# Attention in short pairs: where VectorE's shifts, ScalarE's exponential and TensorE's scores stand in each engine's order

## The chip, the cores and the metric

One core of one Trainium2 chip. The metric is the device time of one execution of the whole kernel in microseconds (us); the kernel before took 2964.59 us (median of 3 runs, 2961.39 to 2965.38).

## The reference

The kernel computes two transformer blocks in float32 on a sequence of 1024 tokens with 1024 features. Only the attention of the first block is touched by the change. It has 16 heads of width 64 in two groups of keys, and three branches per head, whose outputs are summed with gates:

```python
s_c = einsum(q, k_cmp);  p_c = masked_softmax(s_c, ...)      # compressed keys
imp = einsum('bghqn,nj->bgqj', p_c, overlap)                 # importance of each block of 64 keys
score = where(valid_b, imp + FORCE_BONUS * forced, NEG_INF)
_, idx = top_k(score, 8)                                      # 8 blocks are selected
p_s = masked_softmax(q @ k_selected)                          # selected branch
p_w = masked_softmax(q @ k_window)                            # window of 512 keys
o = g0 * (p_c @ v_cmp) + g1 * (p_s @ v_selected) + g2 * (p_w @ v_window)
```

## The kernel before

**Tiles and order.** Queries are taken in tiles of 128 (qt = 0 to 7), and for each tile and each of the two groups there is a segment of 8 heads. Two heads are a pair; pairs are numbered m = 0 to 63, four to a segment, so qt = m // 8. Pairs m < 32 (`PAIRS_SHORT`, qt 0 to 3, one to four key tiles) are *short*: their scores of one branch fit into one PSUM bank. This document calls head 2m the even and 2m+1 the odd head of pair m. Every engine has its own hand-written order of the loop over m; semaphores join them, and each engine goes through its own order strictly. The heads of pair m+2 (`ahead`) are prepared while pair m is transposed and multiplied with the values. In the lines, `where(n)` gives the place of head n, and "branch" 0 is the selected, 1 the window branch.

**What happens to a head n.** TensorE computes the scores of both branches (`pe_scores`, L891, matmuls L904 and L905; each waits until the scores two heads earlier have been shifted). VectorE adds the mask, stores the sum and takes the minimum (a *shift*, `dve_shift`, L1082). ScalarE takes the exponential and its sum (`act_exp`, L1000). VectorE takes the reciprocal of both sums (`dve_inverse`, L1095). POOL multiplies by it and by the gate (`pool_probs`, L1107). Two pairs later TensorE transposes the probabilities (`pe_turn`, L908: one *turn* is up to four 128x128 transposes into one of two PSUM banks, and it waits until ScalarE has copied what stood in that bank), ScalarE copies a turn to SBUF (`act_copy`, L1006), and TensorE multiplies with the values (`pe_use`, L922, L933). A pair has 1, 2, 3 or 4 turns for qt = 0, 1, 2, 3 (`batches_of(m)[0]`; the short pairs have one batch only). The output is written by ScalarE (`act_out_hi`) and its low part by VectorE (`dve_out_lo`, L1214), one pair later.

**Once in a segment.** At m = 0, 2, 6, 10, ... (`SCORED`) TensorE also transposes the gated compressed probabilities (L965) and computes compressed scores (L956); ScalarE copies them, POOL adds the mask, VectorE takes the minimum (`dve_cmp_min`, L1169), POOL subtracts it (L1127), and ScalarE takes the exponential at the end of its pair (L1030). One pair later (`SUMMED`) VectorE sums them (`dve_cmp_sum`, L1173) and POOL normalises and gates. At m = 1, 4, 8, 12, ... (`SELECTED`) VectorE selects blocks (`dve_select`, L1185 to L1192). At m = 0, 4, 8, ... ScalarE casts the queries of the next segment (L657) ahead of its copies, and VectorE takes their low part (`dve_queries_lo`, L662) at the end of the pair.

**The three orders that the change touches.** TensorE (`pe_attention`, L977): scores of the even head ahead, compressed work, all turns of the pair, scores of the odd head ahead, use. ScalarE (`act_attention`, L1051): copies of the pair, exponentials of the even head, output of the pair before, exponentials of the odd head. VectorE (`dve_attention`, L1229): two shifts of the even head, compressed work and selection, one shift of the odd head, reciprocal of the even head, the other shift, low output, reciprocal of the odd head, queries.

At m = 31 the head ahead is the first long one (n = 64). Its shift waits until all four turns of pair 31 are done, since its buffer overlaps those of the short heads (L1088 to L1090). The first turn of pair 32 that uses the third bank waits for the low output of pair 31 (L867).

Of the kernel before, what the change touches and what calls it, by code (L numbers as in the profile page):

```python
# [105 lines left out]
def build(nc, a, out):  # L106
# [686 lines left out]
    def batches_of(m):  # L793

        n = len(chunks_of(qt_of(m)))
        first = n if n <= 4 else (n + 1) // 2
        return [range(0, first)] + ([range(first, n)] if first < n else [])
# [15 lines left out]
    PAIRS_SHORT = N_SHORT // 2  # L813
# [73 lines left out]
    def waits_for_all(m):  # L887

        return m + 1 == PAIRS_SHORT

    def pe_scores(pe, n):  # L891

        s, qt, g, j = where(n)
        pe.wait_ge(q_lo, s + 1)
        for branch in range(2):
            if not short(n):
                pe.wait_ge(shifted, 2 * n - 1 + branch)
            elif n >= 2:
                pe.wait_ge(shifted, 2 * n - 3 + branch)
            lo, hi = (P * max(0, qt - 4) if branch else 0), P * qt + P  # L900
            for c in range(lo, hi, 512):
                end = min(c + 512, hi)
                out = scores_of(n, branch)[:, c - lo:end - lo]
                nc.tensor.matmul(out, QS[s % 2][:, j, :], KHD[g][:, branch, c:end], start=True, stop=False)  # L904
                last = nc.tensor.matmul(out, QS[s % 2][:, j, :], KLD[g][:, branch, c:end], start=False, stop=True)  # L905
            last.then_inc(s_done, 1)
# [61 lines left out]
    def pe_attention(pe):  # L968
        pe.wait_ge(k_hi, 4)
        pe.wait_ge(k_lo, 4)  # L970
        pe.wait_ge(evacuated, jobs_before(U_BR))
        pe_scores(pe, 0)
        pe_scores(pe, 1)
        pe_cmp_turn(pe, 0)
        pe_scores(pe, 2)
        pe_scores(pe, 3)
        for m in range(PAIRS_ALL):  # L977
            s, ahead = m // PAIRS, ahead_of(m)
            if ahead:
                pe_scores(pe, 2 * ahead)  # L980
            if m and len(batches_of(m - 1)) > 1:
                pe_use(pe, m - 1, batches_of(m - 1)[1])
            if next_seg(m, 2):
                pe_cmp_turn(pe, s + 1)
            if m in SCORED:
                pe_cmp_scores(pe, SCORED[m])
            b = batches_of(m)
            for i in b[0]:
                pe_turn(pe, m, i)
            if ahead and not waits_for_all(m):  # L990
                pe_scores(pe, 2 * ahead + 1)
            pe_use(pe, m, b[0])
            if ahead and waits_for_all(m):
                pe_scores(pe, 2 * ahead + 1)
            if len(b) > 1:
                for i in b[1]:
                    pe_turn(pe, m, i)
        pe_use(pe, PAIRS_ALL - 1, batches_of(PAIRS_ALL - 1)[-1])
# [43 lines left out]
    def act_attention(act):  # L1042
        for i in range(3):
            act.wait_ge(g1_out[i], 16 * g1_tiles(i))
        for n in range(4):
            if n == 2:
                act_cmp_copy(act, 0)
            act_exp(act, n, 0)
            act_exp(act, n, 1)
        act_split(act, U_BR + 1)  # L1050
        for m in range(PAIRS_ALL):  # L1051
            ahead, b = ahead_of(m), batches_of(m)
            if next_seg(m, 2):
                act_cmp_copy(act, next_seg(m, 2))
            if m in SCORED:
                act_cmp_scores(act, SCORED[m])
            if next_seg(m, 0):
                act_queries_hi(act, next_seg(m, 0))
            if ahead and len(b) > 1:
                act_exp(act, 2 * ahead, 0)  # L1060
            if m >= PAIRS_SHORT:
                act_out_hi(act, m - 1)
            for i in b[0]:
                act_copy(act, m, i)
            if ahead:
                if len(b) == 1:
                    act_exp(act, 2 * ahead, 0)
                act_exp(act, 2 * ahead, 1)
            if 0 < m < PAIRS_SHORT:
                act_out_hi(act, m - 1)  # L1070
            if ahead:
                act_exp(act, 2 * ahead + 1, 0)
                act_exp(act, 2 * ahead + 1, 1)
            if len(b) > 1:
                for i in b[1]:
                    if not dve_copies(b[1], i):
                        act_copy(act, m, i)
            if m in SCORED:
                act_cmp_exp(act, SCORED[m])
        act_out_hi(act, PAIRS_ALL - 1)  # L1080
# [140 lines left out]
    def dve_attention(dve):  # L1221
# [7 lines left out]
        for m in range(PAIRS_ALL):  # L1229
            ahead, b = ahead_of(m), batches_of(m)  # L1230
            if ahead:
                dve_shift(dve, 2 * ahead, 0)
                dve_shift(dve, 2 * ahead, 1)
            if m >= PAIRS_SHORT:
                dve_out_lo(dve, m - 1)
            if m in SUMMED:
# [4 lines left out]
                dve_select(dve, SELECTED[m])  # L1241
            if m >= PAIRS_SHORT and next_seg(m, 1):
                dve_queries_lo(dve, next_seg(m, 1))
            if ahead:
                dve_shift(dve, 2 * ahead + 1, 0)
                dve_inverse(dve, 2 * ahead)
                dve_shift(dve, 2 * ahead + 1, 1)
# [2385 lines left out]
```

## Time and profile before

| what | value |
|---|---|
| median of 3 runs | 2964.59 us |
| profiled execution, its own time | 2968.41 us |
| its span | 2966.6 us |
| TensorE matmul busy | 2901.7 us, 98% |
| VectorE busy | 2032.5 us, 69% |
| ScalarE busy | 1447.7 us, 49% |
| GpSimd (POOL) busy | 466.8 us, 16% |
| mean granted clock | 0.987 |

The attention of the first block runs from 472 to some 990 us, its short pairs to 669. The shares are means over the whole kernel, whose other stages are long matrix products; for this change the stage from 472 to 669 us must be read by itself. In the timelines PE is TensorE, ACT is ScalarE and DVE is VectorE; merged instructions have one row with their count, and a bracket tells how long the engine had been idle and what it waited for.

### The profile page before, as it was taken

The numbers are of one execution on the slowest core, as the hardware profiler recorded it, in microseconds if no ns is written. First come the engines' busy times: TensorE is split into PE (matmuls) and PEld (weight loads), VectorE is DVE, ScalarE is ACT, GpSimd is POOL, SyncE is SP. The second block draws the span as 40 slices with busy tenths as digits, with TensorE's granted clock in tenths as the row PEclk, the third lists the DMA queues.
The fourth block names the chain that finished last, engine by engine and source line by source line (L and its number), as shares of the span: only waits on it lengthen the run. The fifth ranks groups of instructions, "written<-read, shape, count | busy, mean of one in ns | idle before, by whom it ended". The sixth has DMA issues, their size and how long they took to land.

```text
span 2966.6 us, 42764 instructions
## 1 busy us (share of the span) xinstructions
PE 2901.7 (98%) x16282; PEld 2407.7 (81%) x16282; DVE 2032.5 (69%) x3369; ACT 1447.7 (49%) x2448; POOL 466.8 (16%) x764
## 2 busy tenths in 40 slices
PE   9999999899999999999999999999999999999998
PEld 6888888778998887888888888777888788878886
DVE  6653246766775348999989952375655877778888
ACT  4552125887776125445544431275742544444445
POOL 0110004765554120000000000262012000000000
PEclk9999997999999999999999999999999999999999
DMA  4222231000000511333334323001102244474422
GB/s 151 73 84 71 82 117 44 2 1 2 2 2 1 200 56 64 114 114 114 109 133 178 121 86 125 29 2 36 43 29 72 100 166 161 161 302 148 155 100 86
DMA packets 89017, 269.50 MB, mean 91 GB/s; under 512 B 10496, under 2 KB 13696, under 8 KB 88432
## 3 DMA queue, kind: packets, MB, share of 16 engines
q1 hardware_dynamic: 77840, 226.63, 21.5%
q0 software_dynamic: 10976, 40.15, 3.9%
q8 instruction: 131, 2.15, 0.3%
q14 instruction: 70, 0.57, 0.1%
HBM read 190.73 MB, written 70.25 MB: 88 GB/s over the span
## 4 chain that ended last, share of the span: by engine, by line
PE 88%; DVE 4%; ACT 4%; issue 2%; DMA 1%; POOL 0%; SPq 0%; ACTq 0%; DVEq 0%; POOLq 0%
PE PS L256 31%; PE PS L3243 23%; PE PS L3265 15%; PE PS L919 3%; PE PS L933 3%; PE PS L905 2%; PE PS L904 2%; PE PS L1563 1%; PE PS L1598 1%; PE PS L1585 1%; PE PS L956 1%; ACT P_SHORT L1003 1%; PE PS L280 1%; ACT PT L1013 1%; PE PS L947 1%
## 5 line engine op out<-in xcount | busy, mean ns | idle before, releaser
L228 DVE TENSOR_TENSOR WLO<-RAW,WHI 128x1024 fp32r<-128x1024 f32 x94 | 115.7, 1231 | 361.4 <-ACT WHI L223 360.7
L223 ACT CAST WHI<-RAW 128x1024 fp32r<-128x1024 f32 x94 | 98.4, 1048 | 531.2 <-PE PS L256 511.1
L256 PE MATMUL PS<-HLO,WHI 128*128 128x512 f32 x992 | 306.4, 390 | 0.0
L3265 PE MATMUL PS<-DXH,PWH 128*128 128x512 f32 x656 | 256.2, 391 | 3.7 <-DVE DXL L2618 3.7
L3265 PE MATMUL PS<-DXH,PWL 128*128 128x512 f32 x656 | 255.9, 390 | 0.0
L3265 PE MATMUL PS<-DXL,PWH 128*128 128x512 f32 x656 | 255.7, 390 | 0.0
L3243 PE MATMUL PS<-XSH_T,PWH 128*128 128x512 f32 x596 | 233.1, 391 | 5.3 <-DVE PWL L2394 2.4
L3243 PE MATMUL PS<-XSL_T,PWH 128*128 128x512 f32 x596 | 231.9, 389 | 0.0
L3243 PE MATMUL PS<-XSH_T,PWL 128*128 128x512 f32 x596 | 231.9, 389 | 0.0
L256 PEld LDWEIGHTS PS<-HLO,WHI 128*128 128x128 f32 x992 | 186.8, 188 | 39.2
L3243 PE MATMUL PS<-XSH_B,PWL 128*128 128x512 f32 x456 | 177.4, 389 | 0.0
L3243 PE MATMUL PS<-XSH_B,PWH 128*128 128x512 f32 x456 | 177.4, 389 | 0.0
L3243 PE MATMUL PS<-XSL_B,PWH 128*128 128x512 f32 x456 | 177.4, 389 | 0.0
L256 PE MATMUL PS<-HHI,WHI 128*128 128x512 f32 x512 | 160.7, 395 | 2.7 <-DVE WLO L228 2.7
L256 PE MATMUL PS<-HHI,WLO 128*128 128x512 f32 x512 | 158.1, 390 | 0.0
L2390 ACT CAST PWH<-WS_S 128x512 fp32r<-128x512 f32 x148 | 91.3, 617 | 129.2 <-PE PS L3243 115.8
L3265 PEld LDWEIGHTS PS<-DXH,PWH 128*128 128x128 f32 x656 | 123.6, 188 | 30.5 <-DVE DXL L2618 5.0
L3265 PEld LDWEIGHTS PS<-DXL,PWH 128*128 128x128 f32 x656 | 123.6, 188 | 25.7
L3265 PEld LDWEIGHTS PS<-DXH,PWL 128*128 128x128 f32 x656 | 123.4, 188 | 25.8
L904 PE MATMUL PS<-KHD,QS 128*128 128x512 f32 (+3 forms) x384 | 139.7, 370 | 3.3 <-DVE KF L388 2.2
L3243 PEld LDWEIGHTS PS<-XSH_T,PWH 128*128 128x128 f32 x596 | 111.9, 188 | 30.9 <-DVE PWL L2394 4.2
L1114 POOL TENSOR_SCALAR P_LONG<-P_LONG,HINV,GATE 128x640 f32<-128x640 f32 (+3 forms) x128 | 121.3, 961 | 94.4 <-DVE HINV L1097 93.7
(444 smaller groups left out, 7160.4 us busy)
## 6 DMA issues: line engine op xcount, KB each, us to landing
W<-in_w SPq DMA_DIRECT2D x61, 1024.0 KB, 6.4
RAW<-in_w SPq DMA_DIRECT2D x96, 512.0 KB, 3.3
hidden<-W SPq DMA_DIRECT2D x54, 512.0 KB, 2.7
DXR<-hidden_t SPq DMA_DIRECT2D x24, 1024.0 KB, 5.3
DXR<-hidden SPq DMA_DIRECT2D x18, 1024.0 KB, 5.1
hidden_t<-W SPq DMA_DIRECT2D x32, 512.0 KB, 3.9
hidden_t<-T SPq DMA_DIRECT2D x16, 512.0 KB, 3.1
X<-in_x SPq DMA_DIRECT2D x8, 512.0 KB, 8.2
```

Of the source, the lines that this page charges most:

```text
L223: nc.scalar.copy(WHI[:, slot, :], RAW[:, slot, :]).then_inc(w_hi, 1)
L228: nc.vector.tensor_tensor(WLO[:, slot, :], RAW[:, slot, :], WHI[:, slot, :].bitcast(F32), ALU.subtract).then_inc(w_lo, 1)
L256: last = nc.tensor.matmul(o[:, half], w[:, slot, cols], x(k)[:, half], start=(k == 0 and w is WHI and x is hi), stop=(done and k == kcs - ...
L280: last = nc.tensor.matmul(PAIR[(j + b) % 2][:, half], w[:, (u + b) % 2, cols], x[:, k, half], start=(k == 0 and w is WHI and x is hi), sto ...
L904: nc.tensor.matmul(out, QS[s % 2][:, j, :], KHD[g][:, branch, c:end], start=True, stop=False)
L905: last = nc.tensor.matmul(out, QS[s % 2][:, j, :], KLD[g][:, branch, c:end], start=False, stop=True)
L919: last = nc.tensor.transpose(turn_ps(c)[:, P * (2 * x + e):P * (2 * x + e) + P], src, IDENT[:, :])
L933: last = nc.tensor.matmul(out_ps(m)[half_of(e), :], (VS, VW)[branch][:, kt, g], PT[u % 8][:, 2 * x + e, :], start=False, stop=(u + 1 == us ...
L1114: nc.gpsimd.tensor_scalar(p, p, HINV[:, n % 8, branch:branch + 1], GATE[:, qt, col:col + 1], ALU.mult, ALU.mult).then_inc(p_done, 1)
L2390: nc.scalar.copy(c.pwh[n % 4][:, :], c.raw_of(n)).then_inc(pw_hi, 1)
L3243: last = nc.tensor.matmul(c.banks[q % 2][b], wt[n % 4][:, cols], xt[x][:, k, :], start=(opens and k == 0 and xt is c.xsh and wt is c.pwh), ...
L3265: last = nc.tensor.matmul(DOWN_BANK(i, p), wt[:, cols], xt[:, k, :], start=(opens and k == 0 and wt is d.pwh(n) and xt is d.xh[r]), stop=( ...
```

## The change

VectorE, in short pairs: all four shifts of the two heads ahead come first, then the reciprocal of the even head, and only then the compressed minimum, the sum and the selection; low output and reciprocal of the odd head follow as before. ScalarE, in short pairs of three and four turns (m = 16 to 31): the exponential of branch 0 of the even head ahead stands between the second and the third copy. TensorE, in pairs m = 16 to 29: the odd head's scores of branch 0 stand between the second and third turn, those of branch 1 after the turns. Pairs from m = 32 on keep their orders. No instruction is added or left out.

```diff
--- before.py
+++ after.py
@@ -888,11 +888,11 @@
 
         return m + 1 == PAIRS_SHORT
 
-    def pe_scores(pe, n):
+    def pe_scores(pe, n, branches=(0, 1)):
 
         s, qt, g, j = where(n)
         pe.wait_ge(q_lo, s + 1)
-        for branch in range(2):
+        for branch in branches:
             if not short(n):
                 pe.wait_ge(shifted, 2 * n - 1 + branch)
             elif n >= 2:
@@ -985,9 +985,14 @@
             if m in SCORED:
                 pe_cmp_scores(pe, SCORED[m])
             b = batches_of(m)
+            between = ahead and m < PAIRS_SHORT and not waits_for_all(m)
             for i in b[0]:
+                if between and i == 2:
+                    pe_scores(pe, 2 * ahead + 1, (0,))
                 pe_turn(pe, m, i)
-            if ahead and not waits_for_all(m):
+            if between:
+                pe_scores(pe, 2 * ahead + 1, (1,) if len(b[0]) > 2 else (0, 1))
+            elif ahead and not waits_for_all(m):
                 pe_scores(pe, 2 * ahead + 1)
             pe_use(pe, m, b[0])
             if ahead and waits_for_all(m):
@@ -1061,9 +1066,11 @@
             if m >= PAIRS_SHORT:
                 act_out_hi(act, m - 1)
             for i in b[0]:
+                if ahead and len(b) == 1 and i == 2:
+                    act_exp(act, 2 * ahead, 0)
                 act_copy(act, m, i)
             if ahead:
-                if len(b) == 1:
+                if len(b) == 1 and len(b[0]) <= 2:
                     act_exp(act, 2 * ahead, 0)
                 act_exp(act, 2 * ahead, 1)
             if 0 < m < PAIRS_SHORT:
@@ -1231,6 +1238,10 @@
             if ahead:
                 dve_shift(dve, 2 * ahead, 0)
                 dve_shift(dve, 2 * ahead, 1)
+                if m < PAIRS_SHORT:
+                    dve_shift(dve, 2 * ahead + 1, 0)
+                    dve_shift(dve, 2 * ahead + 1, 1)
+                    dve_inverse(dve, 2 * ahead)
             if m >= PAIRS_SHORT:
                 dve_out_lo(dve, m - 1)
             if m in SUMMED:
@@ -1241,7 +1252,7 @@
                 dve_select(dve, SELECTED[m])
             if m >= PAIRS_SHORT and next_seg(m, 1):
                 dve_queries_lo(dve, next_seg(m, 1))
-            if ahead:
+            if ahead and m >= PAIRS_SHORT:
                 dve_shift(dve, 2 * ahead + 1, 0)
                 dve_inverse(dve, 2 * ahead)
                 dve_shift(dve, 2 * ahead + 1, 1)
```

## Rows read from the trace of the kernel before

**Rows 1.** Windows: length; busy PE, PEld, DVE, ACT, POOL (xcount); clock; DMA share; GB/s.
```profile
472.00:506.00 34.00, 32.53 (x174) 30.07 (x176) 19.99 (x97) 23.82 (x76) 21.38 (x35) 0.50 0.09 32
...
557.00:657.00 100.00, 91.27 (x875) 76.41 (x874) 65.50 (x221) 85.26 (x214) 67.24 (x83) 0.98 0.01 2
...
669.00:990.00 321.00, 315.99 (x3055) 280.97 (x3055) 204.45 (x512) 222.28 (x474) 160.98 (x176) 0.99 0.07 26
```

**Rows 2.** Waits in 556 to 656 us: total, times, longest.
```profile
PE PS L919 <- ACT PT L1013: 7.8, 13, 2.3
```

**Rows 3.** Timeline of TensorE, pair m=27: start, duration, instruction, [idle <- releaser].
```profile
630.66 1.03 PE L919 MATMUL PS<-IDENT,P_SHORT 128*128 128x128 f32 x8
...
631.93 1.14 PE L919 MATMUL PS<-IDENT,P_SHORT 128*128 128x128 f32 x8 [0.24 <-ACT PT L1013]
...
633.94 0.44 PE L947 MATMUL PS<-PCT,VCZ 128*64 128x128 f32 x4
...
637.09 1.04 PE L919 MATMUL PS<-IDENT,P_SHORT 128*128 128x128 f32 x8
```

**Rows 4.** Timeline of ScalarE, the same pair.
```profile
631.29 1.08 ACT L1013 COPY PT<-PS 128x512 f32<-128x512 f32 x2 [0.22 <-PE PS L919]
...
633.60 0.73 ACT L1003 ACTIVATE P_SHORT<-P_SHORT,HMIN 128x512 f32<-128x512 f32 x1
```

**Rows 5.** Timeline of VectorE, m=8 and the first shift of m=9.
```profile
520.91 1.03 DVE L1185 TENSOR_REDUCE IMPC<-EC 128x64 f32<-128x512 f32 x1
...
523.31 0.42 DVE L1092 CUSTOM_DVE_ANT_0 P_SHORT<-PS,MSEL 128x256 f32<-128x256 f32 x1
...
524.99 0.17 DVE L1097 RECIPROCAL HINV<-HSUM 128x2 f32<-128x2 f32 x1 [0.21 <-ACT P_SHORT L1003]
...
526.44 0.42 DVE L1092 CUSTOM_DVE_ANT_0 P_SHORT<-PS,MSEL 128x256 f32<-128x256 f32 x1
```

**Rows 6.** Timeline of ScalarE, the same stretch.
```profile
522.68 0.49 ACT L1003 ACTIVATE P_SHORT<-P_SHORT,HMIN 128x256 f32<-128x256 f32 x1
...
524.37 0.49 ACT L1003 ACTIVATE P_SHORT<-P_SHORT,HMIN 128x256 f32<-128x256 f32 x1
...
526.90 0.51 ACT L1003 ACTIVATE P_SHORT<-P_SHORT,HMIN 128x256 f32<-128x256 f32 x1 [0.85 <-DVE HMIN L1092]
```

**Rows 7.** Timelines of ScalarE and POOL, m=10.
```profile
532.30 0.49 ACT L1003 ACTIVATE P_SHORT<-P_SHORT,HMIN 128x256 f32<-128x256 f32 x1
...
532.87 1.04 POOL L1127 TENSOR_TENSOR EC<-EC,CMIN 128x512 f32<-128x512 f32 x1 [0.80 <-DVE CMIN L1169]
...
534.22 0.62 ACT L1030 ACTIVATE EC<-EC 128x512 f32<-128x512 f32 x1
```

**Rows 8.** Timelines of VectorE, ScalarE and TensorE, m=1 and the start of m=2.
```profile
487.19 0.68 DVE L1173 TENSOR_REDUCE CSUM<-EC 128x8 f32<-128x512 f32 x1
...
487.50 0.39 ACT L1003 ACTIVATE P_SHORT<-P_SHORT,HMIN 128x128 f32<-128x128 f32 x1
...
490.68 1.12 PE L965 MATMUL PS<-IDENT,PCG 128*128 128x128 f32 x4 [1.04 <-POOL PCG L1137]
```

**Rows 9.** Timelines of ScalarE (m=20) and TensorE (m=21).
```profile
586.78 0.61 ACT L1003 ACTIVATE P_SHORT<-P_SHORT,HMIN 128x384 f32<-128x384 f32 x1
...
588.78 1.03 PE L919 MATMUL PS<-IDENT,P_SHORT 128*128 128x128 f32 x8
```

**Rows 10.** Timelines of ScalarE and TensorE, m=31 and m=32.
```profile
661.20 0.83 ACT L1003 ACTIVATE P_LONG<-P_LONG,HMIN 128x640 f32<-128x640 f32 x1 [0.42 <-DVE HMIN L1092]
...
662.20 0.50 PE L904 MATMUL PS<-KHD,QS 128*128 128x512 f32 x1
...
668.73 1.54 PE L919 MATMUL PS<-IDENT,P_LONG 128*128 128x128 f32 x6 [3.00 <-DVE HLO L1217]
```

**Rows 11.** Timeline of POOL, beside the stretch of rows 5.
```profile
525.25 2.12 POOL L1114 TENSOR_SCALAR P_SHORT<-P_SHORT,HINV,GATE 128x256 f32<-128x256 f32 x2 [0.23 <-DVE HINV L1097]
...
529.73 1.09 POOL L1114 TENSOR_SCALAR P_SHORT<-P_SHORT,HINV,GATE 128x256 f32<-128x256 f32 x2 [0.34 <-DVE HINV L1097]
```

## The prediction

> **What bounds the stage now.** Start with the busy times by stage. In the short pairs of one to four key tiles TensorE is busy 91 of 100 us in the later part and runs at half clock in the first 34 us [rows 1]. "Busy" hides small gaps, so next come the waits: in the pairs of three and four tiles the transposes wait 13 times for ScalarE's copy of an earlier bank, 7.8 us in all [rows 2]. That is the largest visible stall, and its causes are two: a bank is free only when its last transposes are copied, and ScalarE comes late after a long cast.
>
> The timeline of one pair of four tiles (m=27) shows the rhythm [rows 3]: two turns (four transposes each, 0.45) at 630.66, the third at 631.93, where 0.90 would do without a wait, so 0.37 lost. From there two turns and the odd head's scores take 2.01, so the scores 1.10, and the next pair's turns begin 6.43 after the first. ScalarE, with two copies in 1.08 and an exponential in 0.73 [rows 4], is busy 85 of 100 us [rows 1]. So here TensorE sets the pace and ScalarE has some 0.8 per pair to spare. With two tiles it is otherwise. At m=8 VectorE does the block selection from 520.91 to 523.31, directly after two shifts, then the rest and the low part of the next queries, and shifts the next head only at 526.44 [rows 5]. ScalarE waits 0.85 for that shift [rows 6] and everything behind it follows. VectorE is "69% busy" and still the bound there.
>
> **The change, part by part.** No instruction is added or removed, no DMA is moved; SP's and POOL's queues keep their order. Only waits move.
>
> A. *Scores between turns*, in the 14 pairs m=16 to 29. At m=18 and 22 only the second turn waits (for ScalarE's copy of the compressed scores), which gains nothing; twelve are left. One branch of the scores is half of 1.10, 0.55 with four tiles and 0.44 with three, and it is put where TensorE stands for 0.37 or more [rows 3]. The pair then takes 6.43 - 0.37 = 6.06: 0.37 saved. The third turn then asks for a copy started at most 0.8 after the first turn; it starts at 0.63, so it fits. Where the wait is longer (2.3 at most) a whole branch is saved, 0.44 or 0.55; where ScalarE sets the pace (m=23, 24) its own idle between copies, 0.5, comes on top. Twelve such at 0.33 to 0.55 give **-5.0**. The ceiling is the whole 7.8 [rows 2].
>
> B. *The inverse first, selection after it.* Until now the selection followed the first two shifts at once and ran while ScalarE was casting and copying. Now it stands behind the inverse of the even head, which waits for that head's second exponential. At m=8 this starts at 522.68 [rows 6]; an inverse comes 0.62 after the start of such an exponential (524.37 to 524.99, [rows 5, 6]), so at 523.30. VectorE stands idle from about 521.65, when its four shifts are done. From the inverse to the next head's shift is 0.20 + 2.40 (selection) + 0.55 (low output; an estimate from what stands between 523.31 and 524.99 beside two shifts) + 1.45 (inverse and queries) = 4.6, so the shift starts at 527.9 and not at 526.44: +1.46. TensorE's next scores wait for the same shift, so nothing hides it. The same working at m=4 gives +1.5 and at m=12 +1.2: together **+4.2**.
>
> C. *The minimum of the compressed scores after the inverse.* At m=10 POOL stood 0.80 for it, subtracted from 532.87 for 1.04, and ScalarE began its compressed exponential at 534.22 without a wait [rows 7]. Now the minimum must wait for the exponential of 532.30: inverse 532.92, minimum 533.12, POOL 533.9 to 534.95, ScalarE at 535.0: +0.75. ScalarE has no idle behind it up to the next use of its copies. By the same working +0.3 at m=6 and 14, +0.6 at m=18 and nothing at m=2, 22 and 26, where ScalarE arrives later or has time to spare. **+1.9**. The sum of the exponentials, moved likewise, and POOL's gates and probabilities behind it come some 2 us later, but are wanted a pair later: nothing, with 0.3 to 2 us of cover; without it the delay is paid once a group of four pairs.
>
> D. *The start, m=0 and 1.* The minimum at m=0 holds ScalarE back by 0.5, and at m=1 the sum (487.19) must follow the inverse after the exponential of 487.50, itself 0.3 later: 488.48. POOL's gate and TensorE's transposes of it, which already wait 1.04 at 490.68 [rows 8], move by the same **+1.3**. ScalarE's wait for the odd head's shift in m=1 disappears, but TensorE at half clock [rows 1] is slower than ScalarE there, so that returns nothing.
>
> E. *The exponential between copies meets the late shift.* In the pair after a selection, copies three and four are queued behind an exponential whose shift B has delayed. m=20: exponential 586.78, inverse near 587.4, next shift 592.05, exponential finished near 593.3, copy usable 0.64 later, 593.9. TensorE (turns from 588.6 instead of 588.78, [rows 9]) wants it at 592.05: 1.87 of idle. With four tiles (m=25, 29): the inverse is 4.36 after the first turn, the next shift 8.96, which is 2.75 into a pair that began 6.2 later. Its result takes 0.7 (0.46 with two tiles [rows 5, 6], and 0.11 for each further tile, the step between the exponentials of [rows 4, 6]), ScalarE wanted it at 1.6, and TensorE has 1.0 of slack: 0.84 each. At m=17 ScalarE is ahead, 0.26. **+3.8**.
>
> F. *The last short pair (m=31).* Its exponential belongs to the first long head, whose shift must wait for all four turns; it starts at 661.20 [rows 10]. Copies three and four were ahead of it and are now behind: 661.20 + 0.83 + 0.64 = 662.67 for the third, and the use ends at 663.7, where the next scores began at 662.20. This is the chain to the output that TensorE awaits for 3.0 us at 668.73. **+1.45**.
>
> Sum: -5.0 + 4.2 + 1.9 + 1.3 + 3.8 + 1.45 = **+7.6 us**. Behind the attention nothing gives it back: TensorE is busy 316 of 321 us after it [rows 1].
>
> A rule to weigh in B: POOL's probabilities now start with the same inverse as the selection. Two POOL operations took 1.09 alone and 2.12 beside VectorE's query subtraction, which runs before the shift of 526.44 [rows 5, 11], which is one engine held by the other. The Trainium skill (SBUF — State Buffer, "Who interferes with whom") says that a VectorE instruction with two SBUF inputs and a GpSimd one that reads SBUF exclude each other and the second waits in full. By that rule the rows agree, and the selection's two small additions could wait behind POOL in the four-tile pairs; taking the end of the POOL pair, about 0.24 each at m=24 and 28, it would make the sum +8.1. I leave it at +7.6.
>
> **The times.** The profiled execution took 2968.4 us (span 2966.6), 3.8 above the median of 2964.6. The sum is made against it, 2976.0, and on the median it gives 2972.2.
>
> **Rivals.**
> 1. *Faster: the waits of B to F are hidden.* If the selection and minimum lie under ScalarE's own lateness, only A is left, -5.0, and shifts that come earlier may clear the rest of the 7.8 [rows 2]; halfway is -6.4, 2958.2. For it: ScalarE is busy 85 us of 100 [rows 1], and its lateness could be the longer. Against: at m=8 ScalarE itself waits for VectorE, and a VectorE held 1.6 us longer cannot be hidden. It decides at the first shift of the pair after a selection: if that is no later than 3.5 us after the exponential, this rival holds. Chance 0.08.
> 2. *Partly absorbed.* ScalarE or VectorE catches up in the pairs with compressed scores, where TensorE has 2.2 us of its own work. If half of B and E is returned (-4.0) the rest is +3.6, 2968.2. Chance 0.27.
> 3. *The clock.* The first 34 us of the stage run at half clock, and over the pairs of three and four tiles the mean is 0.98, some 3.4 us at half clock in 100 [rows 1]; they come after the longest wait, of 2.3 us [rows 2]. B, D and E open gaps of 1.5 to 2 us in five places. If two of them cost one such stretch of 3.4 us (1.7 us lost each), the sum is +11, 2975.6. The Trainium skill (TensorE: Matmul & The Clock Gate, "HAM oscillation") tells of the same: pauses between bursts bring the clock down again. Chance 0.10.
>
> The forecast itself has 0.55. A measurement of this kernel can tell about 0.2%, 5.9 us. Faster by more than that needs nearly the whole of rival 1: 0.04. Within it lie rival 2, the rest of rival 1, and the lower edge of the forecast, whose terms B and E are each uncertain by a third (2.5 us together): 0.34. Slower: 0.62. The range reaches from most of rival 2 to rival 3: 2963 to 2978.
>
> **What would show it.** A: the third turn starts about 1.45 after the first, with a score matmul between. B: a gap of 1.5 us ahead of the reciprocal at m=4, 8, 12, with the selection after it, and the next shift 4.6 after the inverse. C: POOL's subtraction after the reciprocal. D: the compressed transposes in m=2 wait over 2 us. E: waits of PV matmuls (L933) for copies in m=21, 25, 29. F: copies after the 128x640 exponential. I am wrong if the next shift after a selection is not later, or if the stage from 472 to 669 is not longer.

## The result and the profile after

| | before | after |
|---|---|---|
| median | 2965.91 us (6 runs, 2961.39 to 2968.75) | 2978.53 us (6 runs, 2976.33 to 2980.15) |
| profiled execution, its own time | 2968.41 us | 2979.62 us |
| its span | 2966.6 us | 2977.8 us |
| mean granted clock | 0.987 | 0.989 |

The ratio is 1.0045, 95% interval 1.0036 to 1.0055: slower, by 12.6 us between the medians, where the forecast was +7.6 and 2972.2, with a range up to 2978. The direction was right; the size was short by 5.0. The median of before is 2965.91 here and was 2964.59 when the forecast was made, so 1.3 us of the distance between 2978.53 and 2972.2 are the reference's own.

**Where.** The same stretches of the changed kernel as in [rows 1] (windows: length; busy PE, PEld, DVE, ACT, POOL; clock; DMA share; GB/s):

```profile
472.00:506.00 34.00, 25.79 (x180) 22.68 (x180) 20.23 (x94) 24.16 (x80) 21.70 (x35) 0.75 0.09 32
506.00:557.00 51.00, 43.03 (x359) 37.60 (x360) 34.62 (x148) 38.17 (x119) 36.10 (x56) 0.87 0.01 1
557.00:657.00 100.00, 91.25 (x870) 75.20 (x868) 69.32 (x235) 85.37 (x222) 67.32 (x85) 0.98 0.01 2
...
669.00:990.00 321.00, 309.79 (x3040) 275.86 (x3041) 206.43 (x527) 227.08 (x489) 165.07 (x180) 0.99 0.04 16
```

The first surprise stands in the clock column. The first 34 us are partly at full clock (0.75, before 0.50), and the next 51, which had 1.00 before, have 0.87. The busy column has hardly moved in the third window (91.25, before 91.27): it does not show an exchange of one kind of stall for another.

A better ruler than fixed windows is the kernel's own rhythm: TensorE transposes the compressed probabilities (L965) at m = 0, 2, 6, 10, and so on. The table gives the time from one such start to the next, in us, in the timelines of TensorE; "to 0" is the time from the stage's first score matmul to the transposes of m=0, and "32" stands for the first transposes of P_LONG. "Half" is how long TensorE was at half clock from the stage's start to 557 us. The rows "again" are one more execution of the same kernel (e11 and e12 below).

| kernel | to 0 | 0-2 | 2-6 | 6-10 | 10-14 | 14-18 | 18-22 | 22-26 | 26-30 | 30-32 | sum | half |
|---|---|---|---|---|---|---|---|---|---|---|---|---|
| before | 1.73 | 16.65 | 18.99 | 17.94 | 18.54 | 24.31 | 23.59 | 27.60 | 27.53 | 19.55 | 196.43 | 34.1 |
| before, again | 0.91 | 15.65 | 18.28 | 17.92 | 18.55 | 24.17 | 23.57 | 27.62 | 27.51 | 19.53 | 193.71 | 10.2 |
| after | 0.92 | 16.72 | 20.22 | 21.96 | 20.35 | 24.15 | 24.68 | 27.65 | 26.74 | 23.19 | 206.58 | 30.7 |
| after, again | 1.73 | 17.97 | 20.05 | 21.78 | 20.36 | 24.16 | 24.69 | 27.66 | 26.73 | 23.17 | 208.30 | 37.5 |

From 10-14 on the two executions of one kernel agree within 0.02 but for one place (24.31 and 24.17); ahead of that the clock makes them differ. So stretches are compared between executions with the same start: after with before again (both at full clock for the first 10 us), after again with before (both at half clock from the start). The first pair is not quite even: the first half-clock stretch of after is then 17.1 us long, where before again has 3.4 and 6.8 us. After minus before again is +12.87 in the stage and 13.81 in the time of the execution (2979.62 and 2965.81); after again minus before is +11.87 and 10.89 (2979.30 and 2968.41). So the loss is in the stage, and what lies outside it is 1 us either way.

**Term A**, pair m=27, in the timelines of TensorE and ScalarE, beside [rows 3, 4]:

```profile
638.11 1.03 PE L919 MATMUL PS<-IDENT,P_SHORT 128*128 128x128 f32 x8
638.90 0.48 PE L904 MATMUL PS<-KHD,QS 128*128 128x512 f32 x1
...
639.47 1.15 PE L919 MATMUL PS<-IDENT,P_SHORT 128*128 128x128 f32 x8
...
639.79 0.74 ACT L1008 ACTIVATE P_SHORT<-P_SHORT,HMIN 128x512 f32<-128x512 f32 x1
...
644.18 1.04 PE L919 MATMUL PS<-IDENT,P_SHORT 128*128 128x128 f32 x8
```

One branch of the scores stands between the turns, the third turn follows 1.36 after the first without a wait, and the pair takes 644.18 - 638.11 = 6.07 (before 6.43, forecast 6.06). ScalarE's exponential stands between its copies.

**Term B**, m=8 and the start of m=9, in the timelines of VectorE, ScalarE and TensorE, beside [rows 5, 6]:

```profile
526.95 0.17 DVE L1104 RECIPROCAL HINV<-HSUM 128x2 f32<-128x2 f32 x1 [1.62 <-ACT P_SHORT L1008]
527.03 1.06 DVE L1192 TENSOR_REDUCE IMPC<-EC 128x64 f32<-128x512 f32 x1
...
529.50 0.59 DVE L1224 TENSOR_TENSOR HLO<-PS,O_HI 64x128 fp32r<-64x128 f32 x2
...
530.24 0.44 PE L947 MATMUL PS<-PCT,VCZ 128*64 128x128 f32 x4 [1.61 <-DVE HLO L1224]
...
531.57 0.42 DVE L1099 CUSTOM_DVE_ANT_0 P_SHORT<-PS,MSEL 128x256 f32<-128x256 f32 x1
...
532.03 0.51 ACT L1008 ACTIVATE P_SHORT<-P_SHORT,HMIN 128x256 f32<-128x256 f32 x1 [2.33 <-DVE HMIN L1099]
532.14 0.35 PE L904 MATMUL PS<-KHD,QS 128*128 128x256 f32 x1 [0.60 <-DVE HMIN L1099]
```

VectorE stands idle for 1.62 until the reciprocal may start, then selects, and the next shift comes 531.57 - 526.95 = 4.62 later (forecast 4.6). ScalarE waits 2.33 for it (0.85 before, and 0.85 + 1.46 = 2.31 by the forecast). The line that the forecast did not have is TensorE at 530.24: it waits 1.61 for the low output that is queued behind the selection. It does not add to the term, since the wait at 532.14 follows on the same path.

**Terms C and D**, m=10 and m=1, beside [rows 7, 8]:

```profile
490.56 1.12 PE L965 MATMUL PS<-IDENT,PCG 128*128 128x128 f32 x4 [2.56 <-POOL PCG L1144]
...
538.13 0.67 DVE L1176 TENSOR_REDUCE CMIN<-EC 128x8 f32<-128x512 f32 x1
...
538.87 1.04 POOL L1134 TENSOR_TENSOR EC<-EC,CMIN 128x512 f32<-128x512 f32 x1 [1.68 <-DVE CMIN L1176]
...
539.95 0.63 ACT L1035 ACTIVATE EC<-EC 128x512 f32<-128x512 f32 x1 [0.50 <-POOL EC L1134]
```

The transposes of m=2 wait 2.56 for POOL's gate (1.04 before), POOL waits 1.68 for the minimum (0.80), and ScalarE's compressed exponential now waits for POOL.

**Term E**, in the timeline of TensorE, m=21, 25 and 29:

```profile
600.29 0.66 PE L933 MATMUL PS<-PT,VW 128*64 128x128 f32 x8 [1.53 <-ACT PT L1018]
...
627.45 1.15 PE L933 MATMUL PS<-PT,VW 128*64 128x128 f32 x16 [1.04 <-ACT PT L1018]
...
655.23 1.15 PE L933 MATMUL PS<-PT,VW 128*64 128x128 f32 x16 [0.67 <-ACT PT L1018]
```

These are the waits of PV matmuls for a copy, where the forecast put them. The waits of TensorE in 563 to 663 us, the same stretch of the kernel as 556 to 656 before, tell the exchange: total, times, longest, against [rows 2].

```profile
PE PS L919 <- ACT PT L1018: 4.5, 6, 2.0
PE PS L933 <- ACT PT L1018: 3.4, 4, 1.5
```

Of 7.8 us of waits of transposes 4.5 are left, 2.0 of it in one wait near the window's start, and 3.4 of waits of PV matmuls have come. The two totals are almost the same (7.9), as the busy column says.

**The last short pair**, in the timelines of all engines, beside [rows 10]:

```profile
667.72 0.82 DVE L1099 CUSTOM_DVE_ANT_0 P_LONG<-PS,MSEL 128x640 f32<-128x640 f32 x1 [4.57 <-PE PS L919]
...
668.59 0.83 ACT L1008 ACTIVATE P_LONG<-P_LONG,HMIN 128x640 f32<-128x640 f32 x1 [1.75 <-DVE HMIN L1099]
...
669.42 1.05 ACT L1018 COPY PT<-PS 128x512 f32<-128x512 f32 x2
...
670.03 1.15 PE L933 MATMUL PS<-PT,VW 128*64 128x128 f32 x16 [1.24 <-ACT PT L1018]
...
672.81 0.82 DVE L1099 CUSTOM_DVE_ANT_0 P_LONG<-PS,MASK_W 128x640 f32<-128x640 f32 x1
...
673.63 0.67 DVE L1180 TENSOR_REDUCE CSUM<-EC 128x8 f32<-128x512 f32 x1
674.33 0.20 DVE L1181 RECIPROCAL CINV<-CSUM 128x8 f32<-128x8 f32 x1
...
674.61 1.04 POOL L1140 TENSOR_TENSOR EC<-EC,CINV 128x512 f32<-128x512 f32 x1 [11.24 <-DVE CINV L1181]
...
676.77 3.44 POOL L1121 TENSOR_SCALAR P_LONG<-P_LONG,HINV,GATE 128x640 f32<-128x640 f32 x4
...
679.50 2.80 PE L919 MATMUL PS<-IDENT,P_LONG 128*128 128x128 f32 x12 [4.89 <-POOL P_LONG L1121]
```

The three lines from 668.59 on are term F: copies behind the long exponential, and PV waits 1.24. The rest is new. The sum of the compressed exponentials (L1180) stood directly behind the even head's shifts before, 1.50 after the first of them began (660.33 and 661.83), and now stands behind all four, 5.91 after it (667.72 and 673.63). POOL does its gate (1.04, then L1144) ahead of the probabilities in its own order, so the probabilities of P_LONG are late, and TensorE waits 4.89 for them, where it waited 3.00 for the low output. The same shift and the sum before, in the timeline of VectorE:

```profile
660.33 0.82 DVE L1092 CUSTOM_DVE_ANT_0 P_LONG<-PS,MSEL 128x640 f32<-128x640 f32 x1 [4.57 <-PE PS L919]
...
661.83 0.68 DVE L1173 TENSOR_REDUCE CSUM<-EC 128x8 f32<-128x512 f32 x1
```

### The profile page after: what moved, and what is told of

The parts are those of the page before. It is cut to its first block, busy times and chain, and to the rows that moved or that the text cites. A ratio compares the mean times of both kernels' runs of the same rounds, so it can differ in the third digit from the quotient of the medians.

```text
span 2977.8 us, 42778 instructions
## 1 busy us (share of the span) xinstructions
PE 2897.2 (97%) x16282; PEld 2401.5 (81%) x16282; DVE 2033.8 (68%) x3369; ACT 1446.2 (49%) x2448; POOL 466.6 (16%) x764
## 4 chain that ended last, share of the span: by engine, by line
PE 86%; DVE 5%; ACT 4%; issue 3%; POOL 1%; DMA 1%; SPq 0%; ACTq 0%; DVEq 0%; POOLq 0%
PE PS L256 30%; PE PS L3254 23%; PE PS L3276 15%; PE PS L919 3%; PE PS L933 3%; PE PS L905 2%; PE PS L904 2%; ACT P_SHORT L1008 1%; PE PS L1574 1%; PE PS L1596 1%; PE PS L1609 1%; ACT PT L1018 1%; PE PS L956 1%; PE PS L280 1%; PE PS L342 1%
## 5 line engine op out<-in xcount | busy, mean ns | idle before, releaser
L1008 ACT ACTIVATE P_LONG<-P_LONG,HMIN 128x640 f32<-128x640 f32 (+3 forms) x128 | 116.8, 915 | 40.5 <-DVE HMIN L1099 39.7
```

The source lines that it names most:

```text
L1008: nc.scalar.activation(p, p, ACT.Exp, scale=-1.0, bias=HMIN[:, n % 8, branch:branch + 1], accum_out=HSUM[:, n % 8, branch:branch + 1]).the ...
```

## The experiments

All ratios are to the kernel before on the same chip. The segment table of all kernels stands first; the sections refer to it. Up to m=15 the orders of TensorE and ScalarE are those of before in every kernel, so there after, after again, e2, e3 and e9 are the same program.

| kernel | to 0 | 0-2 | 2-6 | 6-10 | 10-14 | 14-18 | 18-22 | 22-26 | 26-30 | 30-32 | sum | half |
|---|---|---|---|---|---|---|---|---|---|---|---|---|
| e1 TensorE and ScalarE new | 0.91 | 15.64 | 19.00 | 17.93 | 18.54 | 22.74 | 22.96 | 26.37 | 25.73 | 21.06 | 190.88 | 17.1 |
| e6 TensorE new alone | 1.53 | 16.65 | 18.73 | 17.93 | 18.55 | 22.49 | 23.28 | 27.23 | 26.42 | 19.54 | 192.35 | 27.3 |
| e5 e1, pair 31 old | 1.27 | 16.66 | 19.01 | 17.94 | 18.55 | 22.75 | 22.98 | 26.39 | 25.73 | 19.54 | 190.82 | 30.7 |
| e2 VectorE new alone | 1.74 | 17.97 | 20.05 | 19.90 | 20.38 | 24.46 | 23.98 | 27.74 | 27.47 | 21.40 | 205.09 | 30.7 |
| e3 after, pair 31 old | 0.92 | 18.17 | 20.18 | 21.96 | 20.38 | 24.14 | 24.69 | 27.63 | 26.73 | 19.81 | 204.61 | 41.0 |
| e9 after, pair 31 old on VectorE | 1.18 | 17.97 | 20.44 | 19.92 | 23.03 | 24.18 | 24.70 | 27.64 | 26.75 | 21.33 | 207.14 | 47.8 |
| e4 all compressed work first | 0.91 | 15.67 | 19.69 | 17.75 | 18.18 | 23.25 | 23.50 | 26.80 | 25.99 | 23.13 | 194.87 | 17.1 |
| e7 selection first | 1.74 | 17.97 | 18.60 | 18.46 | 19.32 | 23.42 | 23.92 | 26.77 | 26.09 | 23.17 | 199.46 | 27.3 |
| e8 minimum and sum first | 1.71 | 16.84 | 20.33 | 19.21 | 19.50 | 24.00 | 24.12 | 27.64 | 26.67 | 23.10 | 203.12 | 34.1 |
| e10 selection first, m=4, 8 | 1.74 | 17.97 | 18.64 | 18.44 | 20.33 | 24.13 | 24.70 | 27.63 | 26.73 | 23.17 | 203.48 | 27.3 |

**e1: TensorE's and ScalarE's orders new, VectorE's as before.** Against the changed kernel:

```diff
                 dve_shift(dve, 2 * ahead, 1)
-                if m < PAIRS_SHORT:
-                    dve_shift(dve, 2 * ahead + 1, 0)
-                    dve_shift(dve, 2 * ahead + 1, 1)
-                    dve_inverse(dve, 2 * ahead)
...
-            if ahead and m >= PAIRS_SHORT:
+            if ahead:
```

> TensorE's and ScalarE's new orders with VectorE's order of before. Theory 'VectorE's deferral is the loss': the filled turns save 5.0 us, the last short pair costs 1.5 (its copies stand behind the first long exponential), so about -3.5 us against before (ratio 0.9988), and no wait of TensorE for a copy above 1 us in m=21, 25, 29. Rival 'the exponential between copies is the loss': slower than before by 3 us or more (1.001 or above).

Measured: 0.9992, interval 0.9983 to 1.0001 (median 2963.30). The ratio rules out the rival, but does not by itself tell the theory from no change; the segments do. From m=14 to m=30 it takes 97.80 where before again takes 102.87: -5.07, and at 30-32 it loses 1.53. Term A is -5.0 as forecast, and ScalarE's half of term F is +1.5.

**e2: VectorE's order new, the others as before.** The lines above the other way round, added to the kernel before.

> VectorE's new order alone. Theory: terms B (4.2), C (1.9), D (1.3) and the later sum at m=31 (1.9) stay and part of E (2), so +9 to +11 us against before (1.003 to 1.0037). Rival 'the exponential between copies is the loss': less than +4 us (below 1.0014).

Measured: 1.0038, interval 1.0026 to 1.0050 (median 2977.41). The loss is VectorE's order. But the 2 us of E that were expected in it are not there: TensorE and ScalarE as before do not lose at m=25 and 29 (27.74 and 27.47 against 27.62 and 27.51), so term E needs the other orders too, and 30-32 still loses 21.40 - 19.53 = 1.87, without any change on ScalarE.

**e3: the changed kernel, with pair 31 as before on VectorE and ScalarE.**

```diff
-                if ahead and len(b) == 1 and i == 2:
+                if ahead and len(b) == 1 and i == 2 and not waits_for_all(m):
...
-                if len(b) == 1 and len(b[0]) <= 2:
+                if len(b) == 1 and (len(b[0]) <= 2 or waits_for_all(m)):
...
-                if m < PAIRS_SHORT:
+                if m + 1 < PAIRS_SHORT:
...
-            if ahead and m >= PAIRS_SHORT:
+            if ahead and m + 1 >= PAIRS_SHORT:
```

> The changed kernel, but pair 31 keeps the orders of before on VectorE and ScalarE. Theory: the boundary costs 3.4 us (1.5 by the exponential between copies, 1.9 because the sum, POOL's gate and then POOL's probabilities of the first long pair come later and are wanted at once), so 3.4 us faster than the changed kernel: +9 against before (1.0031). Rival 'only the exponential counts there': 1.5 us faster than the changed kernel, +11. Rival 'the clock makes up for it': no difference from the changed kernel, +12.6 (1.0042).

Measured: 1.0031, interval 1.0019 to 1.0043 (median 2975.52). The intervals of this ratio and of that of after overlap, so here too the segments decide: 30-32 takes 19.81, so 3.4 of the 3.66 us that the boundary cost are back.

**e4: sum, minimum and selection between the four shifts and the reciprocal.**

```diff
                     dve_shift(dve, 2 * ahead + 1, 1)
-                    dve_inverse(dve, 2 * ahead)
...
                 dve_select(dve, SELECTED[m])
+            if ahead and m < PAIRS_SHORT:
+                dve_inverse(dve, 2 * ahead)
```

> The changed kernel with sum, minimum and selection between the four shifts and the reciprocal of the even head. Theory 'the wait of the reciprocal ahead of the selection is the loss': B falls from 4.2 to about 0, C to 0, D to 0.5, E to below 1, and 3 us at m=31 stay, less the 5.0 of the filled turns: -1 to +2 us against before (0.9997 to 1.0007). Rival 'four shifts ahead of the selection are too many': still +6 us or more (1.002).

Measured: 1.0005, interval 0.9996 to 1.0014 (median 2967.88). 6-10 and 10-14 are even shorter than before (17.75 and 18.18), and only 2-6 is longer (19.69 against 19.00 of e1, whose clock was alike), so with one and two tiles the four shifts ahead cost next to nothing together (72.20 up to m=14 against 72.02 of e1); it is the place of the work behind the reciprocal that costs. With three and four tiles they cost 1.74 (99.54 in 14 to 30 against 97.80 of e1): the fourth shift waits for the odd head's last scores, 1.24 at m=24, and the selection is behind it. At the boundary it loses as much as the full change (23.13). In its timelines of VectorE and TensorE, m=24 and the boundary:

```profile
608.19 0.69 DVE L1099 CUSTOM_DVE_ANT_0 P_SHORT<-PS,MASK_W 128x512 f32<-128x512 f32 x1 [1.24 <-PE PS L905]
...
608.81 1.09 DVE L1192 TENSOR_REDUCE IMPC<-EC 128x64 f32<-128x512 f32 x1
...
660.14 0.82 DVE L1099 CUSTOM_DVE_ANT_0 P_LONG<-PS,MASK_W 128x640 f32<-128x640 f32 x1
...
660.89 0.68 DVE L1180 TENSOR_REDUCE CSUM<-EC 128x8 f32<-128x512 f32 x1
...
666.78 2.79 PE L919 MATMUL PS<-IDENT,P_LONG 128*128 128x128 f32 x12 [4.85 <-POOL P_LONG L1121]
```

The sum is ahead of the reciprocal here, and TensorE waits 4.85 all the same. So at m=31 it is the place behind the odd head's shifts that is dear, not the place behind the reciprocal.

**e5: e1 with ScalarE's pair 31 as before.** The first two changes of e3, on e1.

> TensorE's new order and ScalarE's new order in m=16 to 30; pair 31 and VectorE as before. Theory: it drops the 1.5 us that the exponential between copies costs at m=31, so 1.5 us below the kernel with both orders of TensorE and ScalarE (-2.7 against before): about -4.2 us, ratio 0.9986. Rival 'the wait for the low output at the boundary hides it': the same as that kernel, 0.9992.

Measured: 0.9990, interval 0.9981 to 0.9999 (median 2962.49). 30-32 is 19.54, as before. This is the best version found: some 3 us faster by the ratio, less than a measurement of this kernel can surely tell from no change. Its stage is 190.82 against 193.71 of before again and 196.43 of before.

**e6: scores between turns alone.** e1 without the change on ScalarE.

```diff
-                if ahead and len(b) == 1 and i == 2:
-                    act_exp(act, 2 * ahead, 0)
...
-                if len(b) == 1 and len(b[0]) <= 2:
+                if len(b) == 1:
```

> Scores between turns alone, ScalarE and VectorE as before. Theory: the filled waits of TensorE give nearly all of term A: -4 to -5 us (0.9985). Rival 'ScalarE's exponential between copies earns it': 0 to -1.5 us (above 0.9995).

Measured: 0.9994, interval 0.9985 to 1.0003 (median 2963.28); the ratio does not decide between the two. The segments do: 99.42 in 14 to 30, so -3.45 against before again, which lies between the theory (-4 to -5) and the rival (0 to -1.5), and is 1.6 less than e1's -5.07. The exponential between the copies has a gain of its own, mostly with four tiles (27.23 to 26.37, 26.42 to 25.73).

**e7: selection ahead of the reciprocal, minimum and sum behind it.**

```diff
-                    dve_inverse(dve, 2 * ahead)
+                    if m not in SELECTED or m in SUMMED:
+                        dve_inverse(dve, 2 * ahead)
...
                 dve_select(dve, SELECTED[m])
+            if ahead and m < PAIRS_SHORT and m in SELECTED and m not in SUMMED:
+                dve_inverse(dve, 2 * ahead)
```

> The changed kernel with the selection of m=4, 8, ..., 28 ahead of the reciprocal, minimum and sum behind it. Theory: B (4.2) and E (3.8) go, so 8 us below the changed kernel: +4.6 against before (1.0016). Rival 'minimum and sum are the loss': less than 4 us below the changed kernel (above 1.0029).

At m=1, which is in both lists, the selection stays behind the reciprocal. Measured: 1.0014, interval 1.0005 to 1.0023 (median 2969.57), so the rival is out. The place of the selection alone is about two thirds of the loss (1.0045 to 1.0014), with what goes with it: this kernel has no second half-clock stretch.

**e8: minimum and sum ahead of the reciprocal, selection behind it.**

```diff
-                    dve_inverse(dve, 2 * ahead)
...
                 dve_cmp_min(dve, SCORED[m])
+            if ahead and m < PAIRS_SHORT:
+                dve_inverse(dve, 2 * ahead)
```

> The changed kernel with minimum and sum ahead of the reciprocal, the selection behind it. Theory: C (1.9), D (about 0.8) and part of the boundary (0.5 of 1.9) go: 3 us below the changed kernel, +9.5 against before (1.0032). Rival 'minimum and sum are the loss': 6 us or more below the changed kernel (below 1.0022).

Measured: 1.0039, interval 1.0025 to 1.0053 (median 2974.22). 10-14 divides cleanly: before again 18.55, e7 19.32 (+0.77, the minimum; forecast 0.75), e8 19.50 (+0.95, the selection), after 20.35 (+1.80, both). Term D goes almost whole (0-2 takes 16.84, before 16.65). The 0.5 expected at the boundary does not come back: 30-32 takes 23.10, since at m=31 the sum is behind the odd head's shifts here too.

**e9: the changed kernel, with VectorE's pair 31 as before.** The last two changes of e3 alone.

> The changed kernel with VectorE's order of before at pair 31 alone (sum and reciprocal of the coarse row ahead of the odd head's shift); TensorE and ScalarE as changed. Theory: at pair 31 the pairs ahead come one at a time, so GpSimd's gate and probabilities of P_LONG have no cover and their 1.9 us goes; ratio to before 1.0036 (about +10.7 us), first transposes of P_LONG at about 204.7 us after the stage's first matmul, against 206.6 for the full change, and VectorE's wait on the coarse reciprocal gone. Rival: the place of the sum doesn't matter and the boundary is long for TensorE's and ScalarE's order alone; ratio 1.0042 (about +12.6 us).

Measured: 1.0037, interval 1.0023 to 1.0051 (median 2977.41), which holds both ratios. The stage sum came out at 207.14 and not at 204.7, for a reason outside pair 31: TensorE ran at half clock for 3.4 us from 520.9 and for 10.2 us from 531.1, and 10-14 takes 23.03 and not 20.35. The boundary by itself is as the theory has it, 21.33 against 23.19: -1.86. In its timelines of VectorE, POOL and TensorE:

```profile
670.98 0.68 DVE L1180 TENSOR_REDUCE CSUM<-EC 128x8 f32<-128x512 f32 x1
...
671.98 1.04 POOL L1140 TENSOR_TENSOR EC<-EC,CINV 128x512 f32<-128x512 f32 x1 [6.83 <-DVE CINV L1181]
...
679.40 2.82 PE L919 MATMUL PS<-IDENT,P_LONG 128*128 128x128 f32 x12 [2.99 <-DVE HLO L1224]
```

POOL waits 6.83 for the reciprocal of the sum, much as in before (7.43), not 11.24, and TensorE waits for the low output again, 2.99. The edit also puts the odd head's shifts of pair 31 back in their old order. That the sum is what counts is read from POOL: in the changed kernel it waits for the sum until 674.61, and its gates and probabilities follow from there without a gap.

**e10: selection ahead of the reciprocals at m=4 and 8 only.** As e4's diff, with `if m not in (4, 8)` and `if m in (4, 8)`.

> The changed kernel with the selection ahead of the reciprocals at pairs 4 and 8 only, behind them elsewhere. Theory: the two selections cost 3 us as such, and TensorE's idle time there lets its clock fall a second time and its output copies wait, some 2 us more; ratio to before 1.0026 (about +7.6 us), and the stretch from pair 6 to pair 10 falls from 22.0 to about 18.5 us. Rival: the clock falls there whatever VectorE's order; ratio 1.0032 (about +9.6 us), and that stretch stays near 20.

Measured: 1.0030, interval 1.0018 to 1.0042 (median 2975.76), between the two, a little nearer the rival's. 6-10 fell from 21.96 to 18.44, as the theory said, and there is no second half-clock stretch. The total cannot choose: its median is 2.8 us below that of after, its stage 3.1 and 4.8 us below those of after and after again, and the interval is 3.6 us wide on either side. That the two selections cost their own 3 us and some 2 us of clock is shown by the segments, not by the ratio.

**e11 and e12: before and after, profiled once more.**

> The kernel before, looked at once more. Theory: whether TensorE is at full clock for the stage's first 10 us differs from one execution to the next of the same kernel; the half-clock stretch from the start is anywhere from 17 to 34 us, and pair 6 comes between 35 and 38 us after the stage's first matmul. Rival: the length of the stretch belongs to the kernel; it is 34 us again.

> The changed kernel, looked at once more. Theory: a second half-clock stretch of 13 to 14 us begins near the selections of pairs 4 and 8 in this execution too, and the first transposes of P_LONG come within 2 us of 206.6 us after the stage's first matmul. Rival: the second stretch was chance; it is missing or 3.4 us long, and the stage is some 2 us shorter.

Measured: 2965.81 and 2979.30 us. e11, in windows cut at its clock's steps (columns as above):

```profile
472.80:482.80 10.00, 7.05 (x64) 6.46 (x64) 4.95 (x27) 9.69 (x27) 5.95 (x10) 0.99 0.20 66
482.80:486.20 3.40, 3.40 (x23) 2.85 (x22) 2.66 (x12) 2.43 (x9) 3.35 (x5) 0.51 0.30 119
486.20:489.60 3.40, 0.88 (x8) 0.74 (x7) 2.10 (x6) 0.84 (x5) 2.46 (x3) 0.99 0.00 0
489.60:496.40 6.80, 6.80 (x40) 6.61 (x38) 3.28 (x20) 3.82 (x13) 3.71 (x7) 0.50 0.00 0
```

10.2 us at half clock here, 34.1 in the first profile of the same kernel, and the stage is 2.72 shorter. Both the theory's bounds and the rival's 34 us missed: the half clock was 10.2 us where I had expected 17 to 34, and m=6 came at 34.84 after the first matmul where I had 35 to 38. What holds is that it differs from one execution to the next. So the first profile of before was at the long end of what this stage takes, and the forecast's sum was made against it. e12 had a second half-clock stretch again, 10.2 us from 509.5 where I had expected 13 to 14, and its stage was 1.7 longer than that of after. Such windows of the first profile of the changed kernel:

```profile
482.80:499.90 17.10, 14.34 (x77) 12.85 (x76) 10.88 (x44) 8.23 (x30) 11.33 (x17) 0.50 0.07 26
499.90:506.70 6.80, 5.17 (x50) 3.97 (x48) 4.59 (x23) 6.04 (x23) 5.12 (x10) 0.99 0.00 1
506.70:520.40 13.70, 13.13 (x72) 12.04 (x71) 8.21 (x38) 7.87 (x26) 8.16 (x14) 0.50 0.01 2
```

## Why the prediction was right in direction and short in size

| term | forecast | measured | from |
|---|---|---|---|
| A | -5.0 | -5.07 | e1 less before again, 14 to 30 |
| B | +4.2 | +3.9 | m=4: 20.05 (after again) less 18.64 (e10); m=8: 19.90 (e2) less 18.44 (e10); m=12: 20.33 (e10) less 19.32 (e7) |
| D | +1.3 | +1.07 and +1.32 | 0-2, after less before again, after again less before |
| C, m=2 to 10 | +1.05 | +1.65 | m=2 and 6: 18.64 and 18.44 (e10) less before again; m=10: e7, +0.77 |
| C and E, 14 to 30 | +4.7 | +5.42 | after less e1: 103.22 - 97.80 |
| F, ScalarE's half | +1.45 | +1.53 | e1, 30-32 |
| sum at pair 31 | 0 | +1.86 | after less e9, 30-32; e2 gives 1.87 |
| second half-clock stretch | 0 (rival 3) | +2.06 and +1.88 | 6-10, after and after again less e2, whose own stretch is 3.4 us |

With D at 1.07 the column of measured terms gives 12.4, against 12.87 for the stage; the rest is not assigned. D's 1.32 is the cleaner of its two numbers, with both executions at half clock throughout 0-2. The terms of B and C up to m=14 are net of the 0.2 to 0.4 that the four shifts alone bring in 6-10 and 10-14 (e4).

**A was right**, and its size to 0.1, but its cause was only two thirds what I said: scores between turns give 3.45, and the exponential between the copies gives 1.6. But for 0.5 of ScalarE's idle at m=23 and 24, I had ScalarE's edit down for losses alone (E and F).

**B, D and F were right**, B step by step: 4.62 from the reciprocal to the next shift, 2.33 of wait on ScalarE.

**E** was right in its place. The waits are 1.53, 1.04 and 0.67 where I had 1.87, 0.84 and 0.84. e2, without it, shows that it needs the other engines' new orders. The 5.42 of C and E in 14 to 30 divide further: 3.02 are the selection behind the reciprocal (after less e7, 103.22 - 100.20), 0.66 minimum and sum (e7 less e4), and 1.74 come with the four shifts already, before anything stands behind a reciprocal (e4 less e1). So the late selection cost less than my 3.8, and the four shifts, which I had not priced, made up for it: that E and C together came near is in part luck. **C** was up to 0.6 too small in the pairs to m=10: m=6 cost 0.52 and not 0.3, and m=2, said to cost nothing, up to 0.36 (the two executions differ in clock there).

**The step that failed** is the last of C: the sum, gates and probabilities "are wanted a pair later: nothing, with 0.3 to 2 us of cover". That holds for the short pairs. At m=31 the next shifts do not run two pairs ahead: they wait for all turns of pair 31, the scores come one head at a time, and the four shifts span 667.72 to 673.6. The sum behind them starts 4.4 later after the first shift than before (5.91 against 1.50), POOL's gate and then P_LONG's probabilities behind it, and TensorE is there already: 1.9 of it reaches TensorE. I had priced F for ScalarE's queue, and had written "without it the delay is paid once a group of four pairs", but had not put VectorE's queue through the one pair whose shifts wait differently. e2, e4 and e9 show this term from three sides: 1.87 with VectorE's order alone, no gain from the place ahead of the reciprocal, and 1.86 back with the place ahead of the odd head's shifts.

**The second term that was missing** is the clock. Rival 3 had the mechanism, with two stretches of 3.4 us that cost 1.7 us each, and a chance of 0.10. The stretch is longer, 13.7 us from 506.7 (10.2 us in the second execution), and cost 2.1 and 1.9 in 6-10. The five executions that are one program up to m=15 bear this out: with the long stretch 6-10 takes 21.96, 21.78 and 21.96 (after, after again, e3), with 3.4 us at half clock it takes 19.90 and 19.92 (e2, from 511.2, and e9). Of the six executions of kernels with the selection behind the reciprocal at m=4 and 8 (after twice, e2, e3, e8, e9) five had a half-clock stretch that began between 505 and 557 us; of the other eight none had. e10 took only these two selections away, and it was gone, in one execution. What exactly brings the clock down stays open: TensorE was busy for 5.17 of the 6.8 us ahead of the fall in after, and for 5.29 of 6.8 in the like place of e10 (500.2 to 507.0), where it did not fall. The forecast had the sum and the rival as alternatives; they came together. The median of +12.6 is beyond even rival 3's +11 because both missing terms are in it; with either alone it would have been in the range, which it leaves by 0.5.

**Rivals 1 and 2.** Nothing of B was hidden or returned: 10-14 and 18-22, where TensorE has compressed work of its own, lose 1.80 and 1.11. Rival 1's test, the next shift no later than 3.5 us after the exponential, fails at m=8: the exponential starts at 526.33, the shift 5.24 later.

**The rule weighed in B.** The rows agree with it. POOL's probabilities and the selection's additions now meet in the pairs of four tiles. In the timelines of VectorE and POOL, m=8 and m=28:

```profile
528.38 0.18 DVE L1195 TENSOR_TENSOR IMP<-IMP,IMPC 128x15 f32<-128x15 f32 x1
...
648.86 1.52 POOL L1121 TENSOR_SCALAR P_SHORT<-P_SHORT,HINV,GATE 128x512 f32<-128x512 f32 x2 [0.28 <-DVE HINV L1104]
...
650.02 0.38 DVE L1195 TENSOR_TENSOR IMP<-IMP,IMPC 128x15 f32<-128x15 f32 x1
```

The same instruction takes 0.18 alone and 0.38 at m=24 and 28, 0.20 more each; it ends at 650.40, and POOL's two end at 650.38. It also takes 0.35 at m=20, which the forecast did not have. The Trainium skill (SBUF — State Buffer, "Who interferes with whom") would have made it 0.24 each by my estimate; I left it out of the sum. At most it is 0.4 to 0.6 of the 0.7 that C and E came out too small; no run separates how much of it reached TensorE.

## What to carry to other kernels

When an instruction is moved behind another in an engine's order, work the move through for the pair, head or tile where the wait of that other instruction is of another kind: the last of a stage, or the first of the next. Cover of "a pair" found in the steady state says nothing there. Keep work that waits for nothing (selection, sums, minima) ahead of what waits for another engine. And take two profiles of the kernel before: if a stage's clock differs between them, compare only stretches with the same start, by events of the kernel and not by fixed windows.

## What the runs showed of the hardware

- TensorE's clock at the start of the stage differs from one execution to the next of the same kernel: half clock for 34.1 or for 10.2 us before 557 us, and 2.72 us in the length of the stage, 2.6 us in the time of the execution (2968.41 and 2965.81). There half clock costs about 0.11 us per us ((196.43 - 193.71) / (34.1 - 10.2)); in e9, where the stretch lies in the segment from m=10 to 14, 10.2 us cost 2.65 (23.03 against 20.38).
- In e8 TensorE was busy 4.51 of 6.8 us (518.5 to 525.3) and its clock stayed at full; in after it was busy 5.17 of 6.8 us (499.9 to 506.7) and the clock fell. The busy time ahead does not order these two.
- A VectorE addition of 128x15 took 0.81 us beside POOL's four probabilities of 128x640 (679.43 in the changed kernel), 0.18 alone. VectorE's next shift waits 2.36 for TensorE behind it, so it held nothing up there.
